# Block 1's mixers with dense projection work placed between their steps

### Which function is being tuned?

```python
hn = rms_norm(h, g_mix[l]) * (1.0 + sc2) + sh2
proj = hn @ w_mix_in[l]                                     # 512 x 1024 @ 1024 x 2560
p_att, p_rwkv, p_conv = jnp.split(proj, [768, 1792], axis=-1)
y_att = sliding_window_sink_attention(p_att, ...)           # 512 wide
y_rwkv = rwkv7_time_mix(p_rwkv, ...)                        # 256 wide
y_conv = short_conv_mix(p_conv, conv_w[l])                  # 256 wide
mixed = jnp.concatenate([y_att, y_rwkv, y_conv], axis=-1) @ w_mix_out[l]
h = h + (1.0 + gt2) * mixed

# the time mix, token by token, for each head
def step(S, inp):
    r_t, w_t, k_t, v_t, kk_t, a_t = inp
    s_kk = jnp.einsum('bhvk,bhk->bhv', S, kk_t)
    S = S * w_t[:, :, None, :] - s_kk[..., None] * (kk_t * a_t)[:, :, None, :] + v_t[..., None] * k_t[:, :, None, :]
    return S, jnp.einsum('bhvk,bhk->bhv', S, r_t)
# then a group norm over each head, a bonus term and a gate
```

### What was edited?

The last four of the 20 projection units (`LATE = 16`) leave the straight sequence and are stepped, one 128-row slice at a time, between the steps of the inverses of chunks 0 and 1. The inverses of chunks 2 and 3 then run beside the attention. Each chunk has its own scratch. Inside an inverse, the two products of a level now cover the full 128 columns of a head instead of the 64 that change. The rows of the output weights are reordered on the host so that the time mix comes last; a unit of the output projection becomes two: `mix_a` over the first 6 slices (attention and convolution), stepped between the state's steps, and `mix_b` over the last 2 (time mix) after the group norm. Each part is added to the residual by its own eviction. The state's update uses one fused operation instead of two, and banks are given to units by hand where stages overlap.

```diff
-        for n in MIX_ORDER:
-            plan(("mix_in", l), wmix_in[l][:, :, n * P:(n + 1) * P], KD, X_FIRST, ACT)
+        for i, n in enumerate(MIX_ORDER):
+            plan(("mix_in", l), wmix_in[l][:, :, n * P:(n + 1) * P], KD, X_FIRST, ACT,
+                 bank=i % 3 if i >= LATE else None)
+
         for n in range(KD):
-            plan(("mix_out", l), wmix_out[l][:, :, n * P:(n + 1) * P], KD, X_FIRST, DVE)
+            plan(("mix_a", l), wmix_out[l][:, 0:6, n * P:(n + 1) * P], 6, X_FIRST, DVE, bank=6 + n % 2)
+        for n in range(KD):
+            plan(("mix_b", l), wmix_out[l][:, 6:8, n * P:(n + 1) * P], 2, X_FIRST, DVE, bank=4 + n % 4, k0=6)
...
+        def late_units(l):
+
+            us = ids["mix_in", l]
+            for n in range(LATE, NP1):
+                u = us[n]
+                ready_unit(u)
+                for k in range(KD):
+                    products(u, [k], H1H, H1L, k == 0, k == KD - 1)
...
+                    yield
...
                 for h in range(MH):
-                    x = pe.matmul(bank[b0][:, h * HD:(h + 1) * HD], L[:, h, :], half(Q, w, 1)[:, h], start=True, stop=True)
+                    x = pe.matmul(bank[b0][:, h * P:(h + 1) * P], L[:, h, :], Q[:, h, :], start=True, stop=True)
...
                 for h in range(MH):
-                    x = pe.matmul(bank[b0][:, 256 + h * HD:256 + (h + 1) * HD], Tm[:, h, :], half(Z, w, 1)[:, h],
-                                  start=True, stop=True)
+                    x = pe.matmul(bank[b0][:, h * P:(h + 1) * P], Tm[:, h, :], Z[:, h, :], start=True, stop=True)
...
+        def output_a(l):
+            for u in ids["mix_a", l]:
+                ready_unit(u)
+                for k in range(units[u].kt):
+                    products(u, [k], H1H, H1L, k == 0, k == units[u].kt - 1)
+                    yield
+
+        def group_norm(l, beside):
             for i in range(2):
                 pe.wait_ge(ACT.sem, ACT.at("rw_y", l, 3))
-                pe.matmul(bank[4 + 2 * i][:], blk, lw[:, i, :], start=True, stop=True).then_inc(
+                pe.matmul(bank[i][:], blk, lw[:, i, :], start=True, stop=True).then_inc(
                     PE.sem, PE.tick("gn_mean", l, i))
...
-            for n, u in enumerate(ids["mix_in", l]):
+            for n, u in enumerate(ids["mix_in", l][0:LATE]):
                 if n >= SLOTS:
                     unit(u, H1H, H1L)
                 beside_projection(l, n)
-            rounds(inverses(l, 0), inverses(l, 1), attention(l, 0), later(2, attention(l, 1)))
-            rounds(prepare(l, 0))
-            for c in range(4):
-                rounds(run_state(l, c), *([prepare(l, c + 1)] if c < 3 else []))
-            group_norm(l)
-            for u in ids["mix_out", l][SLOTS:]:
-                unit(u, H1H, H1L)
+            late = late_units(l)
+            rounds(later(2, inverse(l, 0, False)), late, later(2, inverse(l, 1, False)), late)
+            pe.wait_ge(ACT.sem, ACT.at("rms_rs", l, 3))
+            rms(l, 4)
+            rounds(inverse(l, 2, True), inverse(l, 3, True), attention(l, 0), later(2, attention(l, 1)))
+            pe.wait_ge(DVE.sem, DVE.at("lo", ("conv1", l), 1))
+            for kv in range(2):
+                pe.wait_ge(DVE.sem, DVE.at("lo", ("att", l), kv, 3))
+            output = output_a(l)
+            rounds(state(l), output)
+            group_norm(l, output)
+            for n, u in enumerate(ids["mix_b", l]):
+                unit(u, H1H, H1L, (lambda g, k: ("lo", ("rwkv", l), k)) if n == 0 else None)
```

More of the change, by code:

```diff
@@ L62 @@
 RW_LEVELS = 7
+LATE = 16
 X_FIRST = [(0, 0, T)]
@@ L374, in after_ffn, with last_user @@
         return ("mix", l) if which == 0 else ("ffn", l + 1, 0) if l < DEPTH - 1 else ("mix2", 0)
+    def last_user(u):
+        return max((x for x in range(max(0, u - 60), u) if units[x].bank == units[u].bank), default=None)
     x_sources = [(0, None), (1, None)] + [(2 + r, r) for r in range(4)]
@@ L449, in products @@
                         pe.wait_ge(DVE.sem, DVE.at(*ready(g, k)))
-                    pe.matmul(out, WH[:, s, k, :], hi[:, k, t0:t0 + nt], start=first and k == ks[0], stop=False)
-                    pe.matmul(out, WH[:, s, k, :], lo[:, k, t0:t0 + nt], start=False, stop=False)
-                    m = pe.matmul(out, WL[:, s, k, :], hi[:, k, t0:t0 + nt], start=False, stop=last and k == ks[-1])
+                    pe.matmul(out, WH[:, s, k, :], hi[:, k0 + k, t0:t0 + nt], start=first and k == ks[0], stop=False)
+                    pe.matmul(out, WH[:, s, k, :], lo[:, k0 + k, t0:t0 + nt], start=False, stop=False)
+                    m = pe.matmul(out, WL[:, s, k, :], hi[:, k0 + k, t0:t0 + nt], start=False, stop=last and k == ks[-1])
             if last and g == len(segs) - 1:
@@ L537, in attention @@
             if kv:
-                rms(l, 4)
                 yield
                 yield
+            pe.wait_ge(DVE.sem, DVE.at("inverses", l, kv))
             for b in range(4):
@@ L613, in inverse, with natural @@
                 for h in range(MH):
-                    x = pe.matmul(bank[b0][:, 256 + h * HD:256 + (h + 1) * HD], Tm[:, h, :], half(Z, w, 1)[:, h],
-                                  start=True, stop=True)
+                    x = pe.matmul(bank[b0][:, h * P:(h + 1) * P], Tm[:, h, :], Z[:, h, :], start=True, stop=True)
                 x.then_inc(PE.sem, PE.tick("inv_q", l, c, lv))
                 yield
[L618 to L628, removed]
+                if pause:
+                    yield
+        def natural(l, c):
+            if c == 0:
+                for x in range(2):
+                    pe.wait_ge(DVE.sem, DVE.at("inverses", l, 2 + x))
+                    pe.wait_ge(DVE.sem, DVE.at("lo", ("att", l), x, 3))
+            else:
                 pe.wait_ge(DVE.sem, DVE.at("rw_m", l, c - 1, 2))
@@ L634, in prepare, with within @@
             m.then_inc(PE.sem, PE.tick("nat", l, c))
-            yield
[L636 to L640, removed]
+        def within(l, c, j):
+            lh, rh = ((k2_, kk), (aa, r_), (k2_, r_))[j]
+            banks, at = ((2, 0), (2, 0), (1, 2))[j], (0, 2, 0)[j]
+            if j == 0:
+                pe.wait_ge(ACT.sem, ACT.at("nat", l, c))
+            if j == 2:
+                pe.wait_ge(DVE.sem, DVE.at("rw_m", l, c, 1))
+            for h in range(MH):
+                n = at + h // 2
+                m = pe.matmul(bank[banks[h % 2]][:, n * P:(n + 1) * P], hs(lh, h, c), hs(rh, h, c),
+                              start=True, stop=True)
+                if h == 2:
+                    m.then_inc(PE.sem, PE.tick())
+            m.then_inc(PE.sem, PE.tick("rw_m", l, c, j))
@@ new lines, in state, with nat @@
+        def state(l):
+            natural(l, 0)
+            yield
+            yield
+            within(l, 0, 0)
+            within(l, 0, 1)
+            yield
+            yield
+            within(l, 0, 2)
+            yield
+            for c in range(4):
+                Q, M, more = rw_Q[c // 2][:, c % 2], rw_M[:, c % 2], c < 3
+                def nat(j, h):
+                    return rw_nat[:, c % 2, j, h // 2, 64 * (h % 2):64 * (h % 2) + 64]
+                pe.wait_ge(DVE.sem, DVE.at("rw_m", l, c, 2))
+                if c:
+                    pe.wait_ge(DVE.sem, DVE.at("rw_x", l, c - 1))
+                for half_ in range(2):
+                    if half_:
+                        pe.wait_ge(PE.sem, PE.at("rw_w", l, c, 0))
+                    for h in (half_, half_ + 2):
+                        o, pr = bank[3][:, 64 * h:64 * h + 64], 64 * (h % 2)
+                        if c:
+                            pe.matmul(o, hs(kk, h, c), rw_X[pr:pr + 64, h // 2, :], start=True, stop=False)
+                        m = pe.matmul(o, M[:, 0, h, :], nat(2, h), start=c == 0, stop=True)
+                    m.then_inc(PE.sem, PE.tick("rw_w", l, c, half_))
+                    yield
+                if more:
+                    natural(l, c + 1)
+                yield
+                pe.wait_ge(DVE.sem, DVE.at("rw_w", l, c))
@@ new lines, in state @@
+                yield
+                pe.wait_ge(DVE.sem, DVE.at("rw_u", l, c))
+                if c:
+                    pe.wait_ge(ACT.sem, ACT.at("rw_y", l, c - 1))
+                for h in range(MH):
+                    pr = 64 * (h % 2)
+                    o = bank[4 + h % 2][pr:pr + 64, (h // 2) * P:(h // 2 + 1) * P]
+                    if c:
+                        pe.matmul(o, rw_X[pr:pr + 64, h // 2, :], hs(r_, h, c), start=True, stop=False)
+                    pe.matmul(o, nat(2, h), M[:, 2, h, :], start=c == 0, stop=False)
+                    m = pe.matmul(o, rw_U[:, 64 * h:64 * h + 64], M[:, 1, h, :], start=False, stop=True)
@@ L645, in prepare @@
                     if h == 2:
                         m.then_inc(PE.sem, PE.tick())
[L647 to L676, removed]
@@ L694, in run_state @@
-            m.then_inc(PE.sem, PE.tick("rw_y", l, c))
-            yield
-            yield
```

(242 more changed lines are left out.)

233 lines of the change are left out of this document (110 added, 123 removed).

### Where does the old version spend its time?

The page is one execution under the profiler, slowest core; times in us unless marked ns, Lnnn a source line. Parts: engine busy times, 40 slices in busy tenths (PEclk is TensorE's granted clock), DMA queues, the critical chain, the costliest instruction groups (busy, mean ns, idle before and its releaser), DMA issues.

```text
span 4271.6 us, 45239 instructions
## 1 busy us (share of the span) xinstructions
PE 3823.4 (90%) x18292; PEld 3133.2 (73%) x18292; DVE 2337.2 (55%) x3907; ACT 1454.1 (34%) x2261; POOL 86.0 (2%) x124
## 2 busy tenths in 40 slices
PE   5999988899999999888999896678999979667998
PEld 3888777688878877776888784466888858455886
DVE  5666554477765665534785674446333366445434
ACT  3322452332242234414222423535122252344222
POOL 0000000000000000000000000000000000000000
PEclk8999986799999999768999997888999989888999
DMA  6665210255646643003563221011222212102332
GB/s 219 197 193 158 79 30 1 64 182 183 194 148 195 191 132 88 17 1 104 177 196 114 59 61 40 1 40 40 65 65 62 63 45 78 41 13 67 97 95 84
DMA packets 570831, 414.12 MB, mean 97 GB/s; under 512 B 10848, under 2 KB 535392, under 8 KB 569856
## 3 DMA queue, kind: packets, MB, share of 16 engines
q1 hardware_dynamic: 531680, 269.52, 21.7%
q0 software_dynamic: 32640, 125.84, 8.8%
q10 hardware_dynamic: 6304, 15.89, 1.0%
HBM read 407.95 MB, written 2.10 MB: 96 GB/s over the span
## 4 chain that ended last, share of the span: by engine, by line
PE 83%; DVE 8%; ACT 6%; DMA 2%; issue 1%; ACTq 0%; DVEq 0%
PE bank L450 24%; PE bank L451 24%; PE bank L452 23%; PE bank L883 1%; PE bank L614 1%; PE bank L605 1%; PE bank L856 1%; ACT L953 1%; PE bank L798 1%; ACT L955 1%; DVE OUT L1969 1%; DVE XC L1971 1%; PE bank L608 1%; DVE ada_dump L1542 1%; PE bank L643 1%
## 5 line engine op out<-in xcount | busy, mean ns | idle before, releaser
L450 PE MATMUL bank<-H1H,WH 128*128 128x512 f32 x1856 | 744.1, 401 | 80.4 <-DVE H1L L1593 43.8
L1524 DVE TENSOR_TENSOR WL<-stage,WH 128x1024 fp32r<-128x1024 f32 (+1 forms) x518 | 623.3, 1204 | 259.0 <-ACT WH L946 257.9
L451 PE MATMUL bank<-H1L,WH 128*128 128x512 f32 x1856 | 731.1, 394 | 0.0
L452 PE MATMUL bank<-H1H,WL 128*128 128x512 f32 x1856 | 730.6, 394 | 0.0
L946 ACT CAST WH<-stage 128x1024 fp32r<-128x1024 f32 (+1 forms) x518 | 534.8, 1033 | 552.7 <-DMA stage<-in_w_mlp 250.5
L450 PE MATMUL bank<-HH,WH 128*128 128x512 f32 (+1 forms) x1584 | 568.1, 359 | 42.5 <-DVE HL L1593 26.8
L451 PE MATMUL bank<-HL,WH 128*128 128x512 f32 (+1 forms) x1584 | 563.8, 356 | 0.0
L452 PE MATMUL bank<-HH,WL 128*128 128x512 f32 (+1 forms) x1584 | 562.4, 355 | 0.0
L451 PE MATMUL bank<-GL,WH 128*128 128x512 f32 (+1 forms) x1472 | 545.9, 371 | 0.0
L450 PE MATMUL bank<-GH,WH 128*128 128x512 f32 (+1 forms) x1472 | 545.7, 371 | 0.0
L452 PE MATMUL bank<-GH,WL 128*128 128x512 f32 (+1 forms) x1472 | 545.5, 371 | 0.0
(11 more groups left out here) (369 smaller groups left out, 3883.1 us busy)
## 6 DMA issues: line engine op xcount, KB each, us to landing
ada_w<-in_w_ada POOLq DMA_DIRECT2D x120, 1024.0 KB, 5.5
stage<-in_w_ffn_in SPq DMA_DIRECT2D x176, 512.0 KB, 3.8
stage<-in_w_mlp SPq DMA_DIRECT2D x128, 512.0 KB, 4.0
stage<-in_w_ffn_out SPq DMA_DIRECT2D x64, 512.0 KB, 3.9
stage<-in_w_in SPq DMA_DIRECT2D x46, 512.0 KB, 3.6
stage<-in_w_mix_in SPq DMA_DIRECT2D x40, 512.0 KB, 3.7
stage<-in_w_ffn_out SPq DMA_DIRECT2D x32, 384.0 KB, 3.3
stage<-in_w_mix_out SPq DMA_DIRECT2D x16, 512.0 KB, 5.4
```

The lines of the kernel that those rows point to most:

```text
L450: pe.matmul(out, WH[:, s, k, :], hi[:, k, t0:t0 + nt], start=first and k == ks[0], stop=False)
L451: pe.matmul(out, WH[:, s, k, :], lo[:, k, t0:t0 + nt], start=False, stop=False)
L452: m = pe.matmul(out, WL[:, s, k, :], hi[:, k, t0:t0 + nt], start=False, stop=last and k == ks[-1])
L1524: v.tensor_tensor(WL[:, s, 0:kt], stage[:, s, 0:kt], WH[:, s, 0:kt].bitcast(F32), ALU.subtract).then_inc(DVE.sem, DVE.tick("w_lo", u))
```

### How fast was the old version?

| what | value |
|---|---|
| time, median of 3 runs | 4269.18 us |
| time of the profiled execution | 4272.93 us |
| its span | 4271.6 us |
| TensorE (PE) busy | 3823.4 us, 90% of the span |
| VectorE (DVE) busy | 2337.2 us, 55% |
| ScalarE (ACT) busy | 1454.1 us, 34% |
| mean granted clock of TensorE | 0.917 |
| chain that ended last | PE 83%, DVE 8%, ACT 6%, DMA 2% |

### What was expected?

The prediction took TensorE, nearly full and at a low clock in block 1's mixers, as the bound. Per layer 27 us (state) plus 20 (inverses) less 15 (tail) is 32, 64 us over two: 4205 us, between 4150 and 4255.

### What happened to the run time?

The kernel needs nearly the same time, 0.36% less.

The changed kernel takes 4254.16 us (median of 6 runs, 4247.29 to 4258.78) against 4268.35 us of the kernel before beside it: a ratio of 0.9964, 95% interval 0.9948 to 0.998. It is faster by 14 us, where 64 us were forecast.

The account below looks back on a forecast made before the run.

Parts of the forecast that it names:

- the term for the inverses: Inverses and attention, per layer: 62 us with four units plus 102 us with attention, against about 185 us before: 20 us gained.
- the terms for the state and the tail: Per layer: state with output projection work 78 us instead of 72 and 33 apart, 27 us gained; tail 15 us lost.
- the wider products "nearly free": Inverse matmuls over more columns: taken to cost nearly nothing, with no gain or loss entered in the sum.
- The way to end slower: Woven dense work does not lift the clock: each layer loses about 15 us, kernel takes 4300 us; chance of slower 0.07.

### Why was the prediction wrong?

The direction was right, and so was the claim that the change would lift TensorE's clock. The gain was four to five times too large by the medians, 64 us forecast against 14 us measured. The measured 4254.16 us still lies in the stated range, 0.84 us below its upper end, but that is luck: it says nothing for the sum behind it. Between the profiled executions the term for the inverses gave 6.5 us of the 40 us forecast over both layers, and the terms for the state and the tail together 17.3 us of 24 us.

**The main cause.** One part of the change is worth about 42 us over both layers between the profiled executions, and the rest takes most of it away. Running the inverses' products over 128 columns instead of 64, in the old order and with nothing else changed, made the kernel 33.5 us faster by the medians (4231.18 us). It took 41.7 us out of the two layers' stage of units, inverses and attention, where the clock rose in layer 0 from 0.73 and 0.62 to 0.93. The rest of the change gives 35.2 us of this back: with the wide products that stage takes 227.1 and 226.7 us in the kernel before, 246.3 and 242.7 us in the changed one. Of these, 23.0 us are the new order of the inverses: with only the inverses put back into the old order the stage took 233.0 us in each layer, and the changed kernel became 30 us faster (4224.51 us). The other 12.2 us were not traced to a part of the change. The state's weave and the tail then add 17.3 us, so that the spans differ by 23.3 us and the medians by 14 us. With narrow products the new order cost nothing that can be told from noise: the stage took 251.6 and 243.9 us in the kernel before, and 249.6 and 245.0 us in the changed kernel with narrow products. So the new order leaves the wide products little to gain.

**The step that failed: "20 us gained" in the inverses.** The forecast had 62 us for two inverses woven with four units, 102 us for the other two with the attention, and 185 us for all of it before, per layer. The first two were near: in layer 0 the four units begin at about 536 us, the second pair of inverses at 602.8 us, and the state at 702.9 us, which is 67 and 100 us. The old sum was mis-sized: from 536 us, where the same four units begin in the kernel before, to 708.4 us it was 172 us, not 185. The 185 us would reach back to 523 us, where TensorE still ran units ahead of the four. That leaves about 5 us, and 5.3 and 1.2 us is what the stage gained in the two layers.

The idea behind the step failed too. It took two inverses out of a stretch that has room for them and put them where there is none. Beside the attention they are cheap: with the levels of the two inverses left out, that stretch still took 86 of 95 us in layer 0, since the attention waits for ScalarE and VectorE in turn, some 20 us for a block. Among the dense units they are dear: TensorE was busy for 52 of 52 us there, and running the units first and the two inverses after them took the same time (4246.85 us). The second pair starts 37 us later than the first pair did before (602.8 against 565.7 us).

**The term left out: the wider products "nearly free".** As a cost they were: at the full clock eight of these matmuls took 0.89 to 1.16 us wide and 0.84 to 1.10 us narrow. As a gain they were overlooked: alone they are worth more than the whole change (33.5 against 14 us). Narrowing them again in the new order changed nothing measurable (4248.26 us), so this explains what was possible, not the missed 50 us.

**The state: right in size.** Forecast were 78 us with 33 us of dense work inside, and the stage took 80.7 us in layer 0, against 72.4 us before without dense work. With the dense work taken out of the changed kernel's state it took 79.4 us, at a clock of 0.54 instead of 0.94, and the kernel 4302.42 us. So the weave itself cost 1.3 us, and the other 7.0 us lie between the old state and the rewritten one, both without dense work; the parts of the rewriting were not tried one by one. The tail was forecast 15 us worse than the removal of that work alone; it fell by 17.9 us (58.3 to 40.4 us) where 33 us of work left it, which is 15 us. The two terms together gave 9.6 and 7.7 us a layer where 12 were forecast.

**The way to end slower** (woven dense work does not lift the clock) did not happen: in layer 0 the clock in the two weaves was 0.97 and 0.94. For the inverses the dense work was not needed for that: with wide products two inverses ran at 0.93 without it.

What stays open: the wide products, the old order of inverses and the new state were run together (4224.51 us), but with the attention's scaling factors moved ahead of it. That kernel's first stage is 6 us a layer longer than that of the kernel before with the wide products alone, which are the 12.2 us above; which of the remaining differences costs this was not tried. Nor was it tried whether the wide products lift the clock by their number of columns or because they read them in one run instead of every second block.

### What carries over to other kernels?

Weaving pays where an engine waits or runs at the lower clock, and a stretch that is already full gains nothing from it; before work is moved, ask what it costs where it stands. Work beside a long chain of waits is nearly free, so moving it away saves little and shows the chain. Try the smallest part of a change by itself first: here two edited matmuls, with the two reads of their results, gave more than the whole (33.5 against 14 us).

### What did the runs show of the hardware?

- A stretch in which TensorE's records were denser ran at the lower clock. In the kernel before it was busy for 63.06 of 68 us at a clock of 0.62; with the inverses' products over twice the columns, in the same order, it was busy for 37.64 of 45.8 us at 0.93. The timeline shows two paces: the dense matmuls start 0.43 us apart at the lower level (1.2 GHz), as after the group norm in the changed kernel (799.02, 799.44 and 799.87 us, at a clock of 0.50), and 0.23 us apart at the full one (2.4 GHz). The Trainium skill, "TensorE: Matmul & The Clock Gate", section "What's actually happening", says that "the default state is throttled, and activity releases the throttle". The traces agree for the state, which ran at 0.54 alone and at 0.94 with dense matmuls in it (layer 0). Beside the attention the clock was 0.60 without the inverses' levels, 0.73 and 0.62 with four narrow inverses, 0.93 with four wide ones, 0.79 with two wide ones and 0.73 with two narrow ones.
- At the full clock a fp32 matmul with 128 x 128 weights took as long over 64 columns as over 128: a median of 275 ns in both.
- A weave could be nearly free: 144 dense matmuls, 33 us at 0.23 us each, made the changed kernel's state 1.3 us longer in layer 0 and 3.4 us in layer 1, since the rest of the state ran faster with them.
